# When the weight buffers of an expert loop are refilled: gate and up tiles asked for at their own release

### What does this kernel compute?

```python
def run_block(args):
    toks, e = args
    xb = h_pad[toks]
    return (jax.nn.silu(xb @ w_gate[e]) * (xb @ w_up[e])) @ w_down[e]
...
out = lax.map(run_block, (slot_tok.reshape(n_blocks, MOE_BLOCK), block_exp))
out = out.reshape(n_slots, d) * slot_w[:, None]
routed = jax.ops.segment_sum(out, slot_tok, num_segments=t_count + 1)[:t_count]
shared = (jax.nn.silu(h @ s_gate) * (h @ s_up)) @ s_down
return (routed + shared).astype(h.dtype)
```

### What does the change do?

After it SyncE refills a buffer in two parts. Gate and up tiles are asked for once the gate and up products of the expert in the buffer have ended (`gu`), the down tile once its down product has ended, as before. The passes in `more` and the first loads are as they were.

```diff
-            def load(sp, b, e):
-                for v, w in zip(expert_view(b), weights(e)):
+            def load(sp, b, e, lo=0, hi=3):
+                for v, w in tuple(zip(expert_view(b), weights(e)))[lo:hi]:
                     sp.dma_start(v, w).then_inc(w_in[b], 16)
...
                         for q in range(4):
                             e = expert_at(sp, 4 * r + (4 + q), None)
+                            sp.wait_ge(gu, 4 * r + q + 1)
+                            load(sp, q, e, 0, 2)
                             sp.wait_ge(yprod, 4 * r + q + 1)
-                            load(sp, q, e)
+                            load(sp, q, e, 2, 3)
```

### What did one profiled run look like?

The page is one execution under the profiler, slowest core; times in us unless marked ns, Lnnn a source line. Parts: engine busy times, 40 slices in busy tenths (PEclk is TensorE's granted clock), DMA queues, the critical chain, the costliest instruction groups (busy, mean ns, idle before and its releaser), DMA issues. The chain is left out here.

```text
span 2398.3 us, 31276 instructions
## 1 busy us (share of the span) xinstructions
PE 1946.9 (81%) x10913; PEld 1057.7 (44%) x10914; DVE 849.8 (35%) x2010; ACT 461.6 (19%) x856; POOL 434.1 (18%) x410
## 2 busy tenths in 40 slices
PE   6986868687676999999999944975579899999982
PEld 3443434344243555454555512632435555555551
DVE  2026262625352233232333326294422222222223
ACT  1123322332010111111111101382111111111110
POOL 0003030303101122221222123020012221222222
PEclk8998989898867999999999976998689999999996
DMA  9114272424062899999999854210459999999963
GB/s 298 42 71 131 92 268 81 139 78 152 18 228 113 303 381 370 369 381 353 381 380 380 320 213 166 91 35 14 186 206 365 394 386 379 383 364 378 379 265 157
DMA packets 156731, 581.05 MB, mean 242 GB/s; under 512 B 29456, under 2 KB 55312, under 8 KB 116832
## 3 DMA queue, kind: packets, MB, share of 16 engines
q1 hardware_dynamic: 130560, 517.63, 57.1%
q0 software_dynamic: 25216, 40.17, 4.9%
q10 hardware_dynamic: 864, 22.02, 2.2%
HBM read 580.47 MB, written 51.07 MB: 263 GB/s over the span
## 5 line engine op out<-in xcount | busy, mean ns | idle before, releaser
L1223 POOL DMA_INDIRECT A<-token_rows,half x128 | 134.6, 1051 | 877.0 <-DVE half L1216 868.0
L1250 PE MATMUL PS<-W,A 128*64 128x256 f32 x2176 | 266.4, 400 | 29.5 <-DMA W<-in_exp_w_down 20.0
L1271 DVE SCALAR_TENSOR_TENSOR A<-A,PS 64x256 f32<-64x256 f32 (+1 forms) x128 | 61.6, 482 | 589.7 <-ACT A L1401 589.7
L1252 PE MATMUL PS<-W,A 128*128 128x512 f32 x448 | 214.2, 634 | 26.2 <-DMA W<-in_exp_w_down 16.9
L1267 PE MATMUL PS<-W,A 128*64 128x512 f32 (+1 forms) x768 | 233.1, 597 | 0.0
L1250 PEld LDWEIGHTS PS<-W,A 128*64 128x64 f32 x2176 | 175.5, 144 | 101.2 <-issue 27.1
L1401 ACT ACTIVATE A<-PS 64x256 f32<-64x256 f32 (+1 forms) x128 | 48.5, 379 | 711.3 <-PE PS L1250 404.1
L1238 PEld LDWEIGHTS PS<-ident,A 64*128 64x128 f32 (+1 forms) x1024 | 125.1, 198 | 110.5 <-issue 96.6
L1238 PE MATMUL PS<-ident,A 64*128 64x64 f32 (+1 forms) x1024 | 142.6, 281 | 13.8 <-DMA A<-token_rows,half 13.8
L1252 PEld LDWEIGHTS PS<-W,A 128*128 128x128 f32 x448 | 88.5, 203 | 133.5 <-issue 123.9
L1428 DVE COPY A<-PS 64x512 f32<-64x512 f32 (+1 forms) x128 | 88.7, 693 | 163.8 <-PE PS L1267 163.8
(11 more groups left out here) (290 smaller groups left out, 2512.7 us busy)
## 6 DMA issues: line engine op xcount, KB each, us to landing
W<-in_exp_w_gate SPq DMA_DIRECT2D x96, 1024.0 KB, 8.4
W<-in_exp_w_up SPq DMA_DIRECT2D x96, 1024.0 KB, 11.2
W<-in_exp_w_down SPq DMA_DIRECT2D x96, 1024.0 KB, 16.9
W<-in_ada_w SPq DMA_DIRECT2D x24, 2048.0 KB, 7.4
HT<-in_exp_w_gate SPq DMA_DIRECT2D x32, 1024.0 KB, 7.5
HT<-in_exp_w_up SPq DMA_DIRECT2D x32, 1024.0 KB, 10.3
A<-in_exp_w_down SPq DMA_DIRECT2D x32, 1024.0 KB, 15.9
A<-token_parts ACTq DMA_DIRECT2D x6, 3584.0 KB, 14.2
```

What stands on the lines that cost most here:

```text
L1223: return pool.indirect_dma_start(XG[o][0:sl, :], None, hd, bass.IndirectOffsetOnAxis(ap=IX[q][0:sl], axis=0), bounds_check=n_tok - 1, oob_ ...
L1250: mm = pe.matmul(PS[g][64 * n:64 * n + 64, 0:HID], x, w[:, n, k, :], start=(k == 0), stop=(k == KD - 1))
L1252: mm = pe.matmul(PS[g][0:sl, :], x, w[:, :, k, :], start=(k == 0), stop=(k == KD - 1))
L1271: weigh = lambda dve, o, g, e, sl: dve.scalar_tensor_tensor(HM[o][0:sl], SU[o][0:sl], XG[g][0:sl, bass.ds(e + D, 1)], up_of(o, sl), ALU.mu ...
```

### How long did it take before?

| | |
|---|---|
| median of 3 runs | 2396.7 us (2395.74 to 2400.13) |
| profiled execution, its own time | 2400.77 us |
| its span | 2398.3 us |
| TensorE busy | 1946.9 us (81%) |
| VectorE / ScalarE / GpSimd busy | 849.8 / 461.6 / 434.1 us |
| mean granted TensorE clock | 0.901 |

### What did the forecast say?

Both loops were taken as bounded by the DMA engines' weight stream and TensorE; 60% of about 21 us of DMA pauses returning gives 13 us, clock dips included, so 2384 us, range 2370 to 2397.

### Did it help?

The kernel now needs 0.54% less time.

The kernel after takes 2386.61 us (median of 7 runs, 2378.88 to 2393.95) against 2398.87 us before (median of 7, 2395.74 to 2404.87): 12.3 us less, ratio 0.9946, 95% interval [0.9929, 0.9963]. The profiled execution took 2386.61 us with a span of 2384.1.

What follows compares the result with a forecast made beforehand.

Steps and rivals of the forecast that it cites:

- Bounded by the weight stream, with TensorE close behind: Both expert loops: DMA engines 0.93 to 0.99 busy, TensorE 58.33 of 60 us in the stretch 1140 to 1200.
- The sum, 60% of 21 us of missing throughput in the loops' full slices: Full slices lack about 10 us in the first loop, 11 in the second; 60% estimated to come back, 13 us.
- Where the transfers pause, TensorE later waits: Expert loops: requests run dry only behind long (128-slot) steps; the page books later waits of 20.0, 16.9 and 8.6 us.
- Clock dips included in the 13 us: Expert loops: the 13 us already includes TensorE's clock dips following the waits, since after them the DMA engines are the limit.
- The rival, a down tile that lands 3 us later and costs 0.3 us a step: Down tile shares DMA with next gate and up; 120 short steps wait, ending near 2410 us; slower given 0.06.

### Why the prediction held, and which of its steps missed

The forecast was 2384 us (2370 to 2397), 13 us less than before; measured were 2386.6 us, 12.3 us less, with an interval of the ratio of 0.9929 to 0.9963.

**The main cause.** The early requests of gate and up keep 2 MB more outstanding at each down product, so the DMA engines stand still less while TensorE works through long (128-slot) steps, and weights that came too late for a later step come in time. TensorE then waits less and keeps its fast clock more of the time. In 10 us near the start of each loop the DMA share rises from 0.55 to 1.02 and from 0.47 to 0.88, and the two loops get 13.2 us shorter. With a third of the weight bytes left out, so that the stream keeps up, an early request changes the loops by 0.1 us: the gain is in the stream and not in the step itself. With 1 MB more outstanding in place of 2 the kernel took 2391.9 us (ratio 0.9962, loops 7.4 us shorter). With the same requests in another order but none earlier it took 2397.0 us (ratio 0.9983, interval 0.9969 to 0.9997, loops 0.3 us shorter); this interval and the change's, 0.9929 to 0.9963, do not meet, so the order may have a small part of its own and cannot be the gain.

**Bounded by the weight stream, with TensorE close behind: right.** Leaving out the up tile's loads takes 72.7 us off the two loops, some 18 off layer 0's and 54 off layer 1's.

**The sum, 60% of 21 us of missing throughput in the loops' full slices: right in size, in part by luck.** The saved time does lie in the middle of the loops: from the 5th to the 53rd expert the DMA engines moved 374 GB/s before and 379 after in layer 0, 382 and 386 in layer 1, and these stretches are 6.3 and 7.9 us shorter. But no row gave the share of 60%, and the step that failed is the one below it: that the gain is these pauses, each filled by its own early request. With the early requests left out at the first four refills of each loop and kept at all the others, the kernel took 2397.0 us (ratio 0.9991), and with them at the first four alone 2396.5 us (0.9997); neither is faster beyond its interval, and together they come to far less than the 0.54% of the change. A large pause lies at the start of each loop, in slices that the sum left out: layer 0's loop begins with the 14th slice (303 GB/s) and layer 1's in the 30th (206), each one slice earlier than the profile's description above has it. There the first refill of gate and up is now asked for 12 us earlier in the work, and the first four steps of layer 0 bring 2.1 MB more in the same 42.6 us. That lead in the stream makes the later waits vanish only if it is kept by asking early ever after: with the start alone, layer 0 was 4.9 us ahead at its 15th expert and 0.3 us at its 20th, where the next long step found its weights late again; with the change it was 4.9 us ahead at both. In layer 1 the start alone kept 4.5 of 6.7 us in its one profile. Why the later refills alone recover so little (2.6 us in layer 0, 0.1 in layer 1) follows only in part from this and stays open.

**"Where the transfers pause, TensorE later waits": right, but the delay was not seen.** A pause at 780 to 790 us is paid at 907 us, at the 15th expert, while the DMA share of every 10 us from 820 to 910 us is 0.95 to 1.03. That the two belong together is shown by the early requests at the first four refills alone, which give the lead of 4.9 us at this expert, and by those at all the others, which give 0.5. The pauses beside a late product (0.88 at 920 to 930 us) come behind it and are not its cause.

**Clock dips included in the 13 us: right, and they are about half.** At the 15th expert, of 4.9 us, 3.2 were waiting and 1.7 a product of 8.83 us that took 7.11 us once its wait was gone. From the 5th to the 53rd expert of the two loops, 14.2 us shorter in all, 7.3 us are TensorE's busy time, though its work is the same, and 6.9 its idle time.

**The rival, a down tile that lands 3 us later and costs 0.3 us a step: it did not come.** The down tile does land later after its issue, by 1.1 us (16.9 to 18.0), yet TensorE's waits for weights in three large groups of gate and up products fell from 45.5 to 40.4 us.

### What carries over to other kernels?

Where a stream and an engine are both near their limit, look for the stream's pauses where the consumer's steps are long, above all at the start of a loop; they may be paid a hundred microseconds later, where the stream looks full (here the pause was at 780 us, the wait at 907). Releasing parts of a buffer as each is used adds look-ahead without memory, and it can win back only time in which the stream now stands still and what those pauses cost the other engine; here the lead had to be held in every later round, or the next long step took it back. To find out whether a gain is in the stream, leave out part of the bytes: if the early request then buys nothing, it is, and the run also shows how much is left (here 72.7 us, of which the change took 13.2).

### What did the runs show of the hardware?

Waits of 2.70 us and of 3.72 us ahead of a product of 16 matmuls cost the same beyond themselves: both products took 8.83 us, against 7.11 us after waits of 0.40 and 0.54 us. After a wait of 2.05 us the product took 7.13 us. In the 10 us of the product behind the wait of 3.72 us the mean granted clock was 0.83. The DMA engines moved up to 394 GB/s in a slice of 60 us of the loops before and up to 395 after, for one core, with gathers and scatters in between: 2 MB more of outstanding requests did not raise that ceiling.
